# Branch gates of a hybrid decoder: the sigmoid written as (1 + tanh(x/2))/2, with the half moved into a later scale

## The edit

The activation of each gate bank becomes a tanh of half the argument, so `gate_tiles` holds t = tanh(x/2) in place of the sigmoid. The VectorE operation that formed `(y * UNSCALE) * gate` now forms `(t + 1) * y`. The factor 0.5 and `UNSCALE`, no longer in `mixT`, are in the scale with which `mixT` is split into high and low parts, `MIX_SCALE = 0.5 * UNSCALE * X_SCALE`. Tiles, shapes, buffers, waits and order are as before.

```diff
+MIX_SCALE = 0.5 * UNSCALE * X_SCALE
...
                         act.wait_ge(*Pn(f"gt{j}"))
-                        act.activation(gate_tiles(j), halves(BANK[f"gt{j}"]), ACT.Sigmoid, scale=UNSCALE)\
+                        act.activation(gate_tiles(j), halves(BANK[f"gt{j}"]), ACT.Tanh, scale=0.5 * UNSCALE)\
                             .then_inc(act_done, 1)
...
                     act.activation(mix16[:, 2 * j:2 * j + 2, 0, :], mixT[:, 2 * j:2 * j + 2, :], ACT.Copy,
-                                   scale=X_SCALE).then_inc(act_done, 1)
+                                   scale=MIX_SCALE).then_inc(act_done, 1)
...
-                    V.scalar_tensor_tensor(out=mixT[:, 2 * j:2 * j + 2, :], in0=halves(4 + j), scalar=UNSCALE,
-                                           in1=gate_tiles(j), op0=ALU.mult, op1=ALU.mult).then_inc(dve_done, 1)
+                    V.scalar_tensor_tensor(out=mixT[:, 2 * j:2 * j + 2, :], in0=gate_tiles(j), scalar=1.0,
+                                           in1=halves(4 + j), op0=ALU.add, op1=ALU.mult).then_inc(dve_done, 1)
...
-                    V.scalar_tensor_tensor(out=mtmp, in0=halves(4 + j), scalar=UNSCALE,
-                                           in1=gate_tiles(4 + j), op0=ALU.mult, op1=ALU.mult).then_inc(dve_done, 1)
+                    V.scalar_tensor_tensor(out=mtmp, in0=gate_tiles(4 + j), scalar=1.0,
+                                           in1=halves(4 + j), op0=ALU.add, op1=ALU.mult).then_inc(dve_done, 1)
...
-                    low_part((mv_[:, :, 0, :], mv_[:, :, 1, :]), mixT[:, 2 * j:2 * j + 2, :], X_SCALE)
+                    low_part((mv_[:, :, 0, :], mv_[:, :, 1, :]), mixT[:, 2 * j:2 * j + 2, :], MIX_SCALE)
```

## The program it belongs to

```python
for i in range(DEPTH):                       # 2
    h = x @ w_in[i]
    q_g, k_g, v_g, r_g, a_g, q_d, k_d, v_d, gate_in = jnp.split(h, SPLIT_POINTS, axis=-1)
    ...
    y_gla = (o.reshape(B, S, GLA_V_W).astype(x.dtype) * jax.nn.silu(r_g)) @ w_gla_o[i]
    y_att = dilated_branch(q_d, k_d, v_d, positions).astype(x.dtype) @ w_att_o[i]
    g_gla, g_att = jnp.split(jax.nn.sigmoid(gate_in), N_BRANCH, axis=-1)
    mix = (g_gla * y_gla + g_att * y_att) @ w_out[i]
    x = layer_norm(DN_ALPHA * x + mix, ln1_g[i], ln1_b[i])
    y_moe = grouped_moe(x, w_router, b_router, w_e_gate[i], w_e_up[i], w_e_down[i])
    x = layer_norm(DN_ALPHA * x + y_moe, ln2_g[i], ln2_b[i])
```

## The kernel as it stood

| | before |
|---|---|
| time, median of 3 runs | 1610.4 us (1609.38 to 1610.97) |
| profiled execution | 1609.56 us, span 1607.8 us |
| PE busy | 1468.8 us (91%) |
| DVE busy | 551.0 us (34%) |
| ACT busy | 515.4 us (32%) |
| DMA moved | 512.52 MB, mean 319 GB/s |
| chain that ended last | PE 66%, DMA 22%, issue 4%, DVE 4%, ACT 3% |

### Its profile

The page is one execution under the profiler, slowest core; times in us unless marked ns, Lnnn a source line. Parts: engine busy times, 40 slices in busy tenths (PEclk is TensorE's granted clock), DMA queues, the critical chain, the costliest instruction groups (busy, mean ns, idle before and its releaser), DMA issues.

```text
span 1607.8 us, 22919 instructions
## 1 busy us (share of the span) xinstructions
PE 1468.8 (91%) x9278; PEld 812.0 (51%) x9278; DVE 551.0 (34%) x714; ACT 515.4 (32%) x608; POOL 2.3 (0%) x7
## 2 busy tenths in 40 slices
PE   5999998999999989889689999989999999898895
PEld 4678677853344323323266785877534343233331
DVE  5639756640111011011165486456401110111002
ACT  6558777430000000000074686773300000000000
POOL 0000000000000000000000000000000000000000
PEclk9999999999999999999979999999999999999998
DMA  9635643879999999999937256348699999999994
GB/s 306 220 106 175 222 159 120 329 283 383 427 428 425 428 428 427 428 427 428 395 109 261 72 202 221 136 184 315 255 421 427 428 426 428 427 428 427 428 427 185
DMA packets 88048, 512.52 MB, mean 319 GB/s; under 512 B 13136, under 2 KB 13264, under 8 KB 63104
## 3 DMA queue, kind: packets, MB, share of 16 engines
q1 hardware_dynamic: 87360, 508.88, 78.5%
q10 hardware_dynamic: 576, 2.10, 0.3%
HBM read 509.92 MB, written 1.05 MB: 318 GB/s over the span
## 4 chain that ended last, share of the span: by engine, by line
PE 66%; DMA 22%; issue 4%; DVE 4%; ACT 3%; SPq 1%; DVEq 0%; ACTq 0%
PE bank L927 27%; PE bank L623 18%; PE bank L639 9%; DMA ring<-in_w_e_gate 8%; DMA ring<-in_w_e_down 6%; DMA area<-in_w_e_gate 5%; PE bank L914 3%; PE bank L888 3%; DMA area<-in_w_e_up 3%; PE bank L594 2%; PE bank L822 1%; ACT ring L1006 1%; PE bank L792 1%; DVE ring L441 1%; ACT L1100 1%
## 5 line engine op out<-in xcount | busy, mean ns | idle before, releaser
L927 PE MATMUL bank<-ring,area 128*64 128x512 f32 x1952 | 432.8, 595 | 35.5 <-DMA ring<-in_w_e_down 15.1
L623 PE MATMUL bank<-xT,ring 128*128 128x256 f16 x2688 | 308.1, 277 | 17.1 <-ACT lnp L1100 7.7
L623 PEld LDWEIGHTS bank<-xT,ring 128*128 128x128 f16 x2688 | 264.4, 99 | 57.4 <-ACT lnp L1100 9.3
L927 PEld LDWEIGHTS bank<-ring,area 128*64 128x64 f32 x1952 | 137.3, 137 | 308.3 <-issue 251.6
L441 DVE SCALAR_TENSOR_TENSOR ring<-ring 128x4096 f16<-128x4096 f32 x48 | 212.3, 4423 | 90.6 <-ACT ring L1006 90.4
L927 PE MATMUL bank<-area 128*64 128x512 f32 x736 | 166.9, 600 | 17.5 <-DMA area<-in_w_e_up 7.2
L1626 DVE TENSOR_TENSOR area<-bank,area 128x512 f32<-128x512 f32 x32 | 22.1, 692 | 465.5 <-PE bank L927 465.5
L1006 ACT ACTIVATE ring<-ring 128x4096 f16<-128x4096 f32 x48 | 173.4, 3612 | 23.5 <-PE bank L623 19.7
L1612 DVE TENSOR_TENSOR x_nat<-x_nat,bank 128x512 f32<-128x512 f32 x64 | 41.4, 683 | 262.9 <-PE bank L914 262.9
L927 PEld LDWEIGHTS bank<-area 128*64 128x64 f32 x736 | 52.7, 138 | 122.3 <-issue 98.0
L1183 ACT ACTIVATE area<-bank 128x512 f32<-128x512 f32 x32 | 19.1, 597 | 274.7 <-PE bank L594 274.7
(11 more groups left out here) (183 smaller groups left out, 969.6 us busy)
## 6 DMA issues: line engine op xcount, KB each, us to landing
ring<-in_w_e_down SPq DMA_DIRECT2D x42, 2048.0 KB, 33.4
ring<-in_w_e_gate SPq DMA_DIRECT2D x40, 2048.0 KB, 34.1
ring<-in_w_e_up SPq DMA_DIRECT2D x40, 2048.0 KB, 33.0
ring<-in_w_in SPq DMA_DIRECT2D x38, 2048.0 KB, 7.9
area<-in_w_e_gate SPq DMA_DIRECT2D x18, 2048.0 KB, 31.8
area<-in_w_e_up SPq DMA_DIRECT2D x14, 2048.0 KB, 25.8
area<-in_w_e_down SPq DMA_DIRECT2D x14, 2048.0 KB, 35.9
spare<-in_w_e_up SPq DMA_DIRECT2D x10, 2048.0 KB, 37.8
```

The source lines that it names most:

```text
L623: mm = pe.matmul(bank[:, b, half * TOK:(half + 1) * TOK], w[:, wi, k, col:col + P], rhs[:, k, xi, :], start=(k == 0 and n == 0), stop=(k = ...
L927: mm = pe.matmul(bank[n * SLOTS:(n + 1) * SLOTS, b, :], lhs(k), weights(c, kk)[:, n * 512:(n + 1) * 512], start=(k == 0), stop=(k == KT - 1))
```

## Expected

It took TensorE, nearly gapless in the attention stage, as the bound, not ScalarE. Gaps 7.7, small waits 2 and clock 2.5 us were taken as 11 in all, 10 after the hand-over: likeliest 1600 us, range 1594 to 1606.

## On the chip

New time over old: 0.9956, so close to no change.

| | before | after |
|---|---|---|
| time, median of 6 runs each | 1610.68 us (1609.18 to 1612.10) | 1603.84 us (1602.56 to 1604.87) |
| ratio, 95% interval | | 0.9956 (0.9946 to 0.9965) |
| span of the profiled execution | 1607.8 us | 1601.4 us |
| ACT busy | 515.4 us | 472.3 us |
| PE busy | 1468.8 us | 1465.2 us |

The kernel is 6.8 us faster. Lines of the kernel after stand two further down: the gate is L1102, the exponential L1116, the ring splits are L1008 (ScalarE, high part) and L443 (VectorE, low part).

What follows compares the result with a forecast made beforehand.

Steps and rivals of the forecast that it cites:

- 32 loads gone: Attention stage, ScalarE: if tanh lies in the exponentials' set, all 16 + 16 table loads of 1.28 us go.
- Most of the 41 us of loads is slack: Attention stage: ScalarE idles for TensorE between units, so most of its 41 us of table loads gains nothing.
- 0.6 us of idle for the first gate of a layer: First gate readout of each layer: about 0.6 us of TensorE idle saved, counted in both layers.
- 7.7 us for six gaps of 1.28 us: TensorE's 6 waits for gate readouts behind 3.6 us ring splits: each loses a 1.28 us load, 7.7 us.
- The 0.4 us wait of the transposes for that exponential: Attention stage: the transposes' 0.4 us wait for an exponential behind a reload goes, counted in both layers.
- 2.5 us for the clock, half of three slow stretches: TensorE matmuls behind long gaps: shorter gaps may keep the clock up, 1.7 us each, half of three counted, 2.5 us.
- The 1.7 us of the prediction for a slow stretch: The 24 matmuls after a long gap took 4.30 us instead of 2.62; a kept-up clock saves 1.7 us each.
- One or two us lost at the hand-over to the experts: From attention stage to expert stream: one or two us of the 11 us gain lost, leaving 10.
- the stream came as much earlier as the front ended: Expert stream, DMA share 1.00: released by ring places the attention stage frees, so an earlier end moves it along.
- 2.0 for small waits: Attention stage, both layers: 0.6 us of first-gate idle and the transposes' 0.4 us wait, 2 x (0.6 + 0.4) = 2 us.

## Looking back

### Why the direction was right and the sum too large

**The main cause.** The change took 32 table loads of 1.28 us off ScalarE, and the time fell from 1610.68 to 1603.84 us, by 6.8. Only the loads at three gates in a layer matter, those that ScalarE reads right behind a 3.6 us split of a weight chunk, with TensorE waiting for the readout: with tanh at these alone, and 20 of the 32 loads back, the kernel took 1602.58 us; with tanh at the other five gates alone, and 20 loads gone, 1611.09 us. To see what it was made of, the stage of a layer is cut into four cycles, each from one such split to the next: a first one without such a gate, a narrow one, in which a unit transposes one tile of probabilities, and two wide ones (the third and the last) with two tiles. The 6.8 us are made of two things. The first is the gap of TensorE in the narrow cycle, 18.31 us before and 17.02 after in layer 0: 1.29 us in each layer, 2.6 in all. The second is TensorE's clock: behind three of the six gaps of 1.9 to 2.5 us the next 24 matmuls took 4.30 to 4.46 us in place of 2.79, and behind the shorter gaps none did. That gave 1.67 us in the narrow cycle of layer 1 and 1.08 in the last cycle of each layer, 3.8 in all. The last 0.4 us are small changes in the other cycles. These parts are read off one profiled execution of each kernel.

**32 loads gone.** Right. The gate loads went from 16 to 0, the exponential's from 18 to 2. The Trainium skill, page "ScalarE: Activation LUTs", section "Table sets: the hidden batching unit", lists tanh in the set of exp; by that rule, the trace agrees, with no load on the gate line after. Its section "What ACT_TABLE_LOAD costs" states 1283 ns for a load, as in the trace, and a drain of some 1.4 us beside it. The trace shows no such time beside the loads of this stage: the load of the gate begins at 231.44 us, when the split of 3.60 us from 227.82 has just ended, and the readout begins at 232.73, 1.29 us after it. A load is priced here by the measurement, 1.28 us.

**Most of the 41 us of loads is slack.** Right. Put against the gain, one us in six was worth something. The 20 loads away from the splits were worth 0.17 us in each layer, in the first cycle. The prediction took 0.6 us of idle for the first gate of a layer, and that was most likely a misreading: the only wait of this size at the start of the stage is one of TensorE for VectorE, 0.55 us in the kernel before and 0.55 in the kernel after. Behind the first gate's readout the next matmuls began at 216.28 us, 0.10 us after the ones ahead of them had ended.

**7.7 us for six gaps of 1.28 us.** This term was sized wrong: it gave 2.6 us. Each gap did shrink, even by 1.4 us, since without the load the readout also begins 0.10 us before the split has ended. But in the four wide cycles nothing of it was left: before, the transposes could begin at 254.88 us, when the exponential behind the second load was done, and VectorE's split of the same weight chunk with the low part of the probabilities behind it would have let them begin only some 0.2 us earlier (an estimate from their times). After, they wait 1.64 us for VectorE. The third cycle went from 20.80 to 20.77 us. The 0.4 us wait of the transposes for that exponential, which the prediction booked as gain too, did not go: a longer one for VectorE took its place. Two limits of almost equal length stood side by side, and only one was in the list of waits. With VectorE's split cut in two and its second half moved behind the scores of the next unit, the kernel after took 1597.09 us, 6.75 less; with the same cut in the kernel before, 1611.26 us, no less. And in the kernel after, 1.3 us of dead ScalarE work put in the place of the first load of each of the three pairs cost nothing in the wide cycles (20.77 and 21.15 us, as without it), while in the narrow ones it cost 2.74 us each by the gap and the clock, and brought the whole kernel to 1609.63 us. The same work in the place of the second load cost nothing anywhere: 1603.96 us.

**2.5 us for the clock, half of three slow stretches.** The mechanism was right, its size too small: all three went, for 3.8 us. That is less than three times 1.67, since the transposes of a wide cycle wait even at full clock: they came 4.30 us after the slow matmuls had begun, in place of 3.18 in the cycle before, so the last cycle lost 1.08 us and not 1.67. The 1.7 us of the prediction for a slow stretch came from 4.30 against 2.62 us, two pieces of the chain of waits with different starts; in TensorE's timeline that stretch is 4.30 against 2.79 us, and the two of layer 1 are 4.46. Where the clock was 0.87 over 13 us before, it is 1.00 after. This is the larger half of the gain. The page "TensorE: Matmul & The Clock Gate" of the Trainium skill, "Part 1: The HAM clock gate", says that a gate sets the clock by how busy the engine has been recently; by that rule, the trace agrees, as the slow matmuls (4.30 and 4.46 us) stand only behind gaps of 1.99 us and more, though not behind every one of them.

**One or two us lost at the hand-over to the experts.** None was. Between the front of layer 0 and the attention stage of layer 1 lie 696.94 us before and 696.85 after, though the DMA engines are full in the experts (share 1.00). As the prediction said, the stream came as much earlier as the front ended.

**The sum.** 7.7 us were foreseen for the gaps against 2.6, 2.0 for small waits against 0.4, 2.5 for the clock against 3.8. These terms make 12.2 us against 6.8; the prediction wrote 11, and took off another 1 for the hand-over. Neither step has a ground in the traces, and both brought the forecast nearer: 1600 us was 3.8 us too low, and the plain sum gives 1598.2, 5.6 too low. That it came so near is in part luck, as two terms were too large and one too small.

What stays open: in the profiled execution of the kernel before, the clock held behind the gap of 2.51 us in layer 0 and fell behind the equal one in layer 1. With tanh away from the splits, and with the cut split before the change, it fell in both. So the clock's share of the gain can differ from one execution to the next by some 1.7 us, and 3.8 us is its share in one of them.

### What to carry to other kernels

A wait in the list says who came last, not by how much: before a gap is booked as gain, look up in the timeline when the second releaser was ready, here VectorE, whose 4.4 us split and low part were ready 0.2 us ahead of the exponential behind the reload. Table loads counted here only where ScalarE started late and TensorE waited, so the function needed to be swapped only there. Price a gap of TensorE with what the clock takes behind it, which was more here (3.8 us) than the gaps themselves (2.6 us).

### What the runs showed of the hardware

TensorE's clock fell, in the 24 matmuls behind, after gaps of 1.99, 2.00, 2.29 and 2.51 us, and held after all those of 1.88, 1.77, 1.66, 1.65 and 1.09 us in the same stage; the gap of 2.51 us once went without, so the length of the gap alone does not decide. The clock fell when TensorE was busy again: in layer 1 of the kernel before the granted clock was 1.00 in the gap, 0.50 (the lower of its two levels, 1.2 of 2.4 GHz) from 1029 to 1031 us, and 1.00 again from 1032 us. The rows give the stretch, then busy us (instructions) of PE, PEld, DVE, ACT, POOL, and the clock, DMA share and GB/s.

```profile
1026.00:1027.70 1.70, 0.01 (x1) 0.01 (x1) 1.70 (x1) 1.69 (x3) 0.00 (x0) 1.00 0.00 0
...
1029.00:1031.00 2.00, 2.00 (x11) 1.45 (x10) 2.00 (x3) 1.03 (x3) 0.00 (x0) 0.50 0.00 0
```

So 1.3 us less on another engine moved TensorE by 1.29 us where the clock held and by 2.97 where it did not (the narrow cycle, layer 0 and layer 1 before against after).
